# First norm taken 128 tokens at a time, its loads in parts, its gain rows transposed first

**Profiler page.** The page is one execution under the profiler, slowest core; times in us unless marked ns, Lnnn a source line. Parts: engine busy times, 40 slices in busy tenths (PEclk is TensorE's granted clock), DMA queues, the critical chain, the costliest instruction groups (busy, mean ns, idle before and its releaser), DMA issues.

```text
span 1642.3 us, 19975 instructions
## 1 busy us (share of the span) xinstructions
PE 1613.1 (98%) x8464; PEld 1043.8 (64%) x8464; DVE 914.2 (56%) x1575; ACT 192.4 (12%) x310; POOL 61.3 (4%) x93
## 2 busy tenths in 40 slices
PE   7999999999999999999999999999999999999997
PEld 3865489974458655999645877997544444444442
DVE  3797676765659876766657576974431212222122
ACT  1321000000114110000002431500100000000000
POOL 2000030000010010010000000000000000000000
PEclk9999999999999999999999999999999999999999
DMA  5632565453533325464535233446799999999994
GB/s 168 212 129 78 179 158 179 154 198 110 207 122 136 119 93 197 131 204 154 196 119 198 103 105 118 162 155 266 297 429 427 427 427 427 427 428 427 427 427 203
DMA packets 116530, 374.64 MB, mean 228 GB/s; under 512 B 9892, under 2 KB 57608, under 8 KB 104408
## 3 DMA queue, kind: packets, MB, share of 16 engines
q1 hardware_dynamic: 112736, 370.36, 59.2%
q0 software_dynamic: 1232, 2.22, 0.7%
q10 hardware_dynamic: 2472, 0.77, 0.2%
HBM read 372.28 MB, written 1.05 MB: 227 GB/s over the span
## 4 chain that ended last, share of the span: by engine, by line
PE 95%; DMA 3%; DVE 1%; ACTq 0%; issue 0%; POOLq 0%; POOL 0%; SPq 0%; DVEq 0%
PE bank L749 15%; PE bank L1010 15%; PE bank L1416 13%; PE bank L680 10%; PE bank L1468 6%; PE bank L692 6%; PE bank L1269 4%; PE bank L1393 3%; PE bank L1422 3%; PE bank L1219 3%; DMA arena<-in_w_up 2%; PE bank L1141 2%; PE bank L993 2%; PE bank L1151 2%; PE bank L1302 2%; PE bank L700 2%
## 5 line engine op out<-in xcount | busy, mean ns | idle before, releaser
L1416 PE MATMUL bank<-arena,mix 128*64 128x512 f32 x640 | 167.8, 592 | 1.8 <-DMA arena<-in_w_up 1.8
L680 PE MATMUL bank<-weights,xT 128*128 128x512 f32 x384 | 168.2, 595 | 0.5 <-DVE xT L1801 0.4
L749 PE MATMUL bank<-arena 128*128 128x512 f32 x296 | 133.2, 592 | 0.0
L2913 DVE TENSOR_TENSOR mix<-mix,bank 128x512 f32<-128x512 f32 x16 | 16.9, 1054 | 207.2 <-PE bank L1416 207.2
L680 PEld LDWEIGHTS bank<-weights,xT 128*128 128x128 f32 x384 | 72.4, 191 | 86.9 <-issue 86.8
L1416 PEld LDWEIGHTS bank<-arena,mix 128*64 128x64 f32 x640 | 54.6, 137 | 110.8 <-issue 110.7
L1416 PE MATMUL bank<-weights,mix 128*64 128x512 f32 x384 | 111.9, 592 | 0.0
L1010 PE MATMUL bank<-arena 128*128 128x128 f32 x960 | 110.5, 275 | 0.0
L1010 PEld LDWEIGHTS bank<-arena 128*128 128x128 f32 x960 | 108.8, 192 | 0.0
L749 PEld LDWEIGHTS bank<-arena 128*128 128x128 f32 x296 | 56.0, 190 | 69.9 <-issue 67.9
L692 PE MATMUL bank<-xT,weights 128*128 128x256 f32 x448 | 98.7, 380 | 0.2 <-DMA weights<-in_w_in 0.2
(11 more groups left out here) (510 smaller groups left out, 2350.8 us busy)
## 6 DMA issues: line engine op xcount, KB each, us to landing
weights<-in_w_in SPq DMA_DIRECT2D x30, 2048.0 KB, 8.2
arena<-in_w_gate SPq DMA_DIRECT2D x20, 2048.0 KB, 17.0
arena<-in_w_up SPq DMA_DIRECT2D x20, 2048.0 KB, 19.4
arena<-in_w_down SPq DMA_DIRECT2D x20, 2048.0 KB, 22.5
weights<-in_w_gate SPq DMA_DIRECT2D x12, 2048.0 KB, 16.1
weights<-in_w_up SPq DMA_DIRECT2D x12, 2048.0 KB, 19.9
weights<-in_w_ffn_gate SPq DMA_DIRECT2D x22, 1024.0 KB, 5.4
weights<-in_w_ffn_up SPq DMA_DIRECT2D x22, 1024.0 KB, 8.0
```

Of the source, the lines that this page charges most:

```text
L680: ins = mm(b[:, :], xT[:, k, t0 + P * t:t0 + P * t + P], w[:, k, :], start=(k == 0), stop=(k == KD - 1))
L749: ins = mm(b[:, :], lhs[:, j, :], rhs[:, j, :], start=(first and j == 0), stop=(last and j == pairs - 1))
L1416: ins = mm(moe_bank[bank][SL * e:SL * e + SL, :], xsE[:, k, SL * e:SL * e + SL], w[e][:, k, :], start=(k == 0), stop=(k == KD - 1), skip_g ...
```

**Old kernel.**

| what | value |
|---|---|
| time, median of 3 (range) | 1643.45 us (1643.19 to 1644.65) |
| profiled execution, time / span | 1644.12 us / 1642.3 us |
| mean granted TensorE clock | 0.998 |
| PE busy | 1613.1 us, 98% |
| DVE, ACT, POOL busy | 914.2 us (56%), 192.4 us (12%), 61.3 us (4%) |
| DMA moved | 374.64 MB, mean 228 GB/s |
| PE's waits for other engines or DMA, 0 to 120 us | 12.1 us for `in_hg_lower_bounds` at the start, then one of 0.2 us |

**Computes.**

```python
def rms_norm(x, gain):
    xf = x.astype(jnp.float32)
    y = xf * lax.rsqrt(jnp.mean(xf * xf, axis=-1, keepdims=True) + NORM_EPS)
    return (y * gain.astype(jnp.float32)).astype(x.dtype)

for i in range(DEPTH):                      # DEPTH = 2
    a = rms_norm(h, attn_norm[i])           # h = x at first
    proj = a @ w_in[i]                      # q, k: the first 2 x 512 columns
    ...                                     # attention, SSD and GLA mixers, output projection
    ...                                     # FFN, gated embedding
...                                         # second block: HGRN2, RG-LRU, top-2 of 32 experts
```

**Change tried.** The load of x is split in two tiles of 128 tokens, and the load of the first weight chunk (the q columns) in two halves of four k-blocks, in the order x0, first weights, x1, second weights. VectorE takes tile 0 through the norm and out of its banks before it begins tile 1. The load of the first layer's `attn_norm` rows has a semaphore of its own; TensorE waits for it alone, and transposes only these eight rows at the start, into one PSUM tile. The full row transposes (which include those eight again) come after k of tile 0 in TensorE's order, and VectorE copies them after the q and k squares of tile 0. GpSimd clears its buffers in layer 0 after both tiles are scaled. There is one PSUM tile more in all, so tiles behind it move by a bank.

```diff
--- before.py
+++ after.py
@@ -88,7 +88,7 @@
 
 def number_tiles():
     first, n = {}, 0
-    for name, count in [("cp", 2)]:
+    for name, count in [("cp", 1)]:
         first[name] = n
         n += count
     for layer in range(DEPTH):
@@ -96,6 +96,9 @@
             if name == "dn" and layer == DEPTH - 1:
                 first["mm"] = n
                 n += 1
+            if name == "lr" and layer == 0:
+                first["cp_rest"] = n
+                n += 2
             first[name, layer] = n
             n += count
     for name, count in SECOND_TILES:
@@ -498,8 +501,14 @@
 
         @block.sync
         def _(sp):
-            sp.dma_start(h[:, :, :], d["x"][0].rearrange("(t p) n -> p t n", p=P)).then_inc(sem("x_loaded"), 16)
+            q_weights = LOADS[0][0][0][3]
+            sp.dma_start(h[:, 0, :], d["x"][0, 0:P, :]).then_inc(sem("x_loaded0"), 16)
+            sp.dma_start(slot(0, 4, 512), q_weights[:, 0:4, :]).then_inc(sem("first_part_full"), 16)
+            sp.dma_start(h[:, 1, :], d["x"][0, P:SEQ, :]).then_inc(sem("x_loaded1"), 16)
+            sp.dma_start(slot(0, 4, 512, 2048), q_weights[:, 4:8, :]).then_inc(chunk_full(0), 16)
             for ch, (parts, _) in enumerate(LOADS):
+                if ch == 0:
+                    continue
                 if ch >= NB:
                     kind, at = freed[ch - NB]
                     if kind == "used":
@@ -617,6 +626,8 @@
                 rsqrt_rows()
                 if layer:
                     g.wait_ge(sem("layer_done"), n.next("layer_done"))
+                else:
+                    g.wait_ge(sem("xn_ready"), NT)
                 g.memset(kz[:, :, :], 0.0)
                 g.memset(lrT[:, :], 0.0)
                 g.memset(xbc[:, :, 0:CONV - 1], 0.0).then_inc(sem("zeros"), 1)
@@ -670,7 +681,8 @@
 
             def tokens_out(tile, ch, turns=range(NT), t0=NM, ahead=None):
 
-                pe.wait_ge(chunk_full(ch), full_at[ch])
+                if ch:
+                    pe.wait_ge(chunk_full(ch), full_at[ch])
                 w = slot(ch, KD, 512)
                 for t in turns:
                     b = claim(tile + t)
@@ -749,19 +761,32 @@
                     ins = mm(b[:, :], lhs[:, j, :], rhs[:, j, :], start=(first and j == 0), stop=(last and j == pairs - 1))
                 return ins.then_inc(psum_full(k), 1) if last else ins
 
-            pe.wait_ge(sem("rows_loaded"), 16 * 17)
+            pe.wait_ge(sem("first_gain_loaded"), 16)
             pe.wait_ge(sem("masks"), 4)
-            for i, (src, r) in enumerate(((prow1, DEPTH * ROWS1), (prow2, 80))):
-                b = claim(i)
-                nc.tensor.transpose(b[:, 0:r], src[0:r, :], ident[0:r, 0:r]).then_inc(psum_full(i), 1)
+            b = claim(TILE["cp"])
+            nc.tensor.transpose(b[:, 0:KD], prow1[0:KD, :], ident[0:KD, 0:KD]).then_inc(psum_full(TILE["cp"]), 1)
+
+            def first_ahead(half):
+
+                half_turned(TILE["n1", 0], 0, half)
+                if half:
+                    pe.wait_ge(chunk_full(0), full_at[0])
+                else:
+                    pe.wait_ge(sem("first_part_full"), 16)
 
             ch = 0
             for layer in range(DEPTH):
                 T = lambda name: TILE[name, layer]
                 if layer == 0:
                     turn(T("n1"), xn, 0, "xn_ready")
-                tokens_out(T("q"), ch, [0], ahead=lambda half: half_turned(T("n1"), 0, half))
+                tokens_out(T("q"), ch, [0], ahead=first_ahead if layer == 0 else lambda half: half_turned(T("n1"), 0, half))
                 tokens_out(T("k"), ch + 1, [0], ahead=lambda half: turn(T("n1"), xn, 1, "xn_ready") if half else None)
+                if layer == 0:
+                    pe.wait_ge(sem("rows_loaded"), 16 * 16)
+                    for i, (src, r) in enumerate(((prow1, DEPTH * ROWS1), (prow2, 80))):
+                        tile = TILE["cp_rest"] + i
+                        b = claim(tile)
+                        nc.tensor.transpose(b[:, 0:r], src[0:r, :], ident[0:r, 0:r]).then_inc(psum_full(tile), 1)
                 tokens_out(T("q"), ch, [1], ahead=lambda half: half_turned(T("n1"), 1, half))
                 tokens_out(T("k"), ch + 1, [1])
                 pe.wait_ge(chunk_full(ch + 2), full_at[ch + 2])
@@ -1510,7 +1535,8 @@
                 r0 = ROWS1 * layer
                 for name, key, cnt in (("an", "attn_norm", 8), ("fn", "ffn_norm", 8), ("cb", "ssd_conv_b", 8), ("gb", "gla_b_gate", 2)):
                     act.dma_start(prow1[r0 + CP1[name]:r0 + CP1[name] + cnt, :],
-                                d[key][layer].rearrange("(c p) -> c p", p=P)).then_inc(sem("rows_loaded"), 16)
+                                d[key][layer].rearrange("(c p) -> c p", p=P)).then_inc(
+                                    sem("first_gain_loaded" if layer == 0 and name == "an" else "rows_loaded"), 16)
                 act.dma_start(prow1[r0 + 16:r0 + 48, :],
                             d["ssd_conv_w"][layer].rearrange("j (c p) -> (j c) p", p=P)).then_inc(sem("rows_loaded"), 16)
             for name, key, cnt in (("n1", "norm1_g_2", 8), ("cb", "conv_b_2", 8), ("br", "lru_b_r_2", 8),
@@ -1940,22 +1966,21 @@
                 scaled(1)
                 norm_evac(tile, 1, gain)
 
-            v.wait_ge(sem("x_loaded"), 16)
-
             for layer in range(DEPTH):
                 T = lambda name: TILE[name, layer]
                 cpl = cp1[:, ROWS1 * layer:ROWS1 * layer + ROWS1]
                 if layer == 0:
-                    for t in range(NT):
-                        sum_squares(t)
-                    for t in range(NT):
-                        scaled(t)
-                    for i, (dst, r) in enumerate(((cp1, DEPTH * ROWS1), (cp2, 80))):
-                        v.wait_ge(psum_full(i), fills(i))
-                        nc.vector.tensor_copy(dst[:, :], psum[i][:, 0:r]).then_inc(psum_free(i), 1)
-                        v.wait_ge(psum_free(i), fills(i))
-                    for t in range(NT):
-                        norm_evac(T("n1"), t, cpl[:, 0:8])
+                    v.wait_ge(sem("x_loaded0"), 16)
+                    sum_squares(0)
+                    scaled(0)
+                    v.wait_ge(psum_full(TILE["cp"]), fills(TILE["cp"]))
+                    nc.vector.tensor_copy(cp1[:, 0:KD], bank(TILE["cp"])[:, 0:KD]).then_inc(psum_free(TILE["cp"]), 1)
+                    v.wait_ge(psum_free(TILE["cp"]), fills(TILE["cp"]))
+                    norm_evac(T("n1"), 0, cpl[:, 0:8])
+                    v.wait_ge(sem("x_loaded1"), 16)
+                    sum_squares(1)
+                    scaled(1)
+                    norm_evac(T("n1"), 1, cpl[:, 0:8])
                 else:
                     layer_end(layer - 1, T("n1"), cpl[:, 0:8])
                     v.wait_ge(sem("bc1_loaded"), 16 * N_ROWS)
@@ -2103,6 +2128,10 @@
 
                 qk_squares(0)
                 if layer == 0:
+                    for tile, dst, r in ((TILE["cp_rest"], cp1, DEPTH * ROWS1), (TILE["cp_rest"] + 1, cp2, 80)):
+                        v.wait_ge(psum_full(tile), fills(tile))
+                        nc.vector.tensor_copy(dst[:, :], bank(tile)[:, 0:r]).then_inc(psum_free(tile), 1)
+                        v.wait_ge(psum_free(tile), fills(tile))
                     v.wait_ge(sem("masks"), 4)
                     nc.vector.tensor_reduce(dt_rows[:, :], ident[:, :].rearrange("p (q r) -> p r q", q=4)[:, GLA_RANK:GLA_RANK + 8, :],
                                             AX.X, ALU.add).then_inc(sem("dt_rows"), 1)
```

**Forecast.** TensorE, busy 98% of the span, was taken as the limit but for its start. First matmul 3.4 us earlier, less 0.4 and 0.1 given back, made 2.9 us (0.18%), so 1640.5 us; range 1639.1 to 1642.6 us.

**Effect.** Change in run time: -0.17%.

| | before | changed |
|---|---|---|
| time, median of 20 (range) | 1644.09 us (1642.63 to 1645.14) | 1641.76 us (1639.69 to 1643.79) |
| ratio to before, 95% interval | | 0.9983 (0.9977 to 0.9989) |
| profiled execution, time / span | 1644.12 / 1642.3 us | 1642.33 / 1640.5 us |
| PE busy | 1613.1 us, 98% | 1613.7 us, 98% |
| first projection matmul | 14.48 us | 9.13 us |

The account below looks back on a forecast made before the run.

Parts of the forecast that it names:

- That the start of TensorE sets the end: TensorE, 98% busy, waits next to nothing after its first projection matmul; a microsecond saved before it should reach the end.
- The first norm: Opening, first 128 tokens: x lands at 4.9 us, norm takes 4.0, turning 2.1; first matmul near 11.1, 3.4 us earlier.
- The query weights (the q columns, the first chunk) in time for their use: Opening loads: first weight part, 1.5 MB into the stream, lands by 7.5 us, the second by 11.5.
- The key weights by about 17.5, just ahead of their use near 18.3: Opening loads: key weights land by about 17.5 us, before TensorE uses them near 18.3.
- the way to a miss: Strongest way to not faster: split loads land late, TensorE waits for query or key weights; 1643.8 us, no own chance.
- Row transposes between matmuls: TensorE's opening: two row transposes now stand between matmuls and give back 0.3 to 0.6 us, 0.4 in the sum.
- The slow first matmuls 0.1 us longer: TensorE's start: the slow first matmuls, two of which take twice the time, may last 0.1 us longer.

**Why the forecast time held, and which of its steps did not.**

The change makes the kernel faster by 0.17% (ratio 0.9983, 0.9977 to 0.9989; medians 2.3 us apart) because TensorE no longer waits for seventeen small rows before its first matmul. It gets no more because k of the first token tile must wait for the key weights (the second chunk, the k columns), which land at 20.3 to 20.8 us. With the wait for all rows put back alone the ratio is 0.9999; with the key weights loaded in two halves it is 0.9961. The forecast was 2.9 us less, 1640.5 us from the 1643.45 us known then; measured were 1641.76 us against 1644.09 us. Its net came near, but two of its steps are wrong by 2 and 3 us and cancel, which is luck.

- That the start of TensorE sets the end: right. In two executions with the same slow stretches (a few us in which the granted clock is halved, 1.2 instead of 2.4 GHz, at a cost of 1.7 us) a lead of 1.85 us at 46 us is one of 2.2 us at the end, and the 4.9 us won at 41 us by the halved key weights became 5.9 us between the medians and 5.3 between the profiled spans.
- The first norm, forecast to give the first matmul at 11.1 us, 3.4 us earlier: mis-sized. It comes at 9.13 us, 5.35 us earlier. The first 128 rows of x land at 4.15 and not 4.9 us. From there to the normalised rows it takes 3.0 and not 4.0 us: the 4.0 were read off a stretch in which both token tiles were under way. There the first tile's root took 1.39 us while VectorE squared the second tile, against 0.55 with VectorE idle. And the 0.99 us for one scaling is the mean of two, which took 0.76 and 1.16 us; the first tile's was the 0.76. The first root in the kernel before:

```profile
7.70 1.39 POOL L609 TENSOR_TENSOR st<-st,mhalf 128x1 f32<-128x1 f32 x1 [3.36 <-DVE st L1784]
```

- The query weights (the q columns, the first chunk) in time for their use: right, TensorE doesn't wait for either half. But while k waits for the key weights the halves bring next to nothing: with x and the query weights loaded whole the first matmul is at 12.03 us, and the kernel takes 1641.38 us, the same as with the change.
- "The key weights by about 17.5, just ahead of their use near 18.3": this is the step that failed. They land at 20.3 to 20.8 us in three profiles with the loads in parts and the small loads where the kernel has them, and q is over at 17.4 us; TensorE waits 2.9 to 3.3 us. The estimate took the bytes ahead of them at the full rate of the transfers and forgot who else was loading. With ScalarE's broadcast rows issued behind the key weights on SyncE, these land at 17.0 us, where the estimate had them, and the kernel takes 1639.06 us. This wait was told as the way to a miss, but had no place in the sum. The trace of the kernel before could have told it: there the key weights are the second of the two loads issued at 1.3 and 1.8 us, and the slower of the two took 18.2 us, so they land at 20.0 us.

```profile
DMA to landing us min/median/max: 10.6/14.4/18.2
```

- Row transposes between matmuls, forecast at 0.4 us: 0.2 us, and no wait of TensorE for VectorE's copies shows in the chain, as said.
- The slow first matmuls 0.1 us longer: q takes 8.2 to 8.5 us against 8.0 before (14.48 to 22.5 us), 0.2 to 0.5.

The sum as measured, in the execution that compares with before: first matmul 5.45 us earlier (9.03 against 14.48), 0.4 lost in q, 2.9 in the wait, 0.3 in the transposes and around them, leaving 1.85 us. The first profile of the changed kernel hides this: k ran at a mean granted clock of 0.62 behind the wait, took 5.40 instead of 3.70 us, and used up what was left, while a like stretch behind the pause of the expert routing, which the profile of before has near 1174 us, was missing.

How the small loads hold the key weights back: from 12 to 16 us the queue of the weights completed 522 packets with 1.07 MB (268 GB/s) and the queue of the small loads 523 packets with 0.09 MB; with the small loads behind them the weights moved at 387 GB/s. The Trainium skill, DMA: Bandwidth & Descriptors, Queues, rings and completion order, says that each DMA engine takes turns between the queues it has work for, a packet at a time. The equal counts agree. They don't account for all of the loss: the small packets took 12.5% of the engines' time, and another tenth of it went unused.

What is not settled: where the slow stretches fall. In eight profiles one is behind the routing pause four times, one in the opening once, and in three there is none but at the very end, when TensorE has no work left; the changed kernel had it once here and once there. Both places are behind a wait of TensorE, but the same waits are there in profiles without it. Its 1.7 us would be a part of the scatter of the times. That filling the wait with matmuls keeps it out of the opening was seen once and is not shown. Nor was it tried whether the halves of the query weights pay once the key weights come in time.

**What to carry to other kernels.**

When a start is moved forward, another resource can become the limit: find its landing in the trace before counting the lead as won, and count all queues that share the transfers, the small ones too. A part load pays for a chunk that TensorE waits for; here the halves of the second chunk paid (ratio 0.9961), and those of the first alone did not. Durations read off a stretch in which two engines worked side by side, or off a mean of two, can be too long for the same work done alone: here 4.0 against 3.0 us.

**What the runs showed of the hardware.**

- Seventeen small loads on a second queue, 0.09 MB from 12 to 16 us, delayed a 2 MB load issued at 2.8 us by 3.6 us (landing 20.6 against 17.0 us), although they were issued later than it.
- A single execution of one core has a stretch at 1.2 GHz behind a short wait of TensorE or has it not, the same kernel once in the opening and once 1150 us later; one costs about 1.7 us, 0.1% here. Two profiles can differ by nearly as much as the change that is studied.
- The first matmuls after the start run at half their later rate, and for how long differs: the first twenty-four instructions took 11.46 us before, 11.88 with the key weights in halves, 12.26 with the wait for all rows put back and 12.60 with the loads whole, where 24 at the later 0.43 us would take 10.3. The Trainium skill, TensorE: Matmul & The Clock Gate, Part 1: The HAM clock gate, calls the number of slow matmuls at a kernel's start run-variable; the two profiles of the changed kernel agree, with 8.23 and 8.47 us for the same sixteen.
- The square root on GpSimd of 128x1 took 0.55 us with VectorE idle, and 1.39 us while VectorE squared 128x1024. VectorE's scaling of 128x1024 took 0.75 us alone, 0.76 beside GpSimd's root, and 1.16 us while GpSimd cleared its buffers.
